# A four-layer convolution and pooling trunk on eight cores: banks of one output chunk, places of two convolutions, and the order of loads and norms at the start

## The chip, the cores and the metric

The kernel runs on the 8 cores of one Trainium2 chip, two dies of four cores. Every core runs the same program on its own part of the sequence, with no exchange. The metric is the device time of the slowest core, in microseconds. In texts below, TensorE is PE in the profile, VectorE is DVE, ScalarE is ACT, GpSimd is POOL and SyncE is SP.

## The reference

Four layers `x <- x + Mixer(RMSNorm(x))`, convolution and pooling in turn, on x of 2 x 16384 x 1024, then a last RMSNorm:

```python
def conformer_conv_branch(h, w_in, dw, dw_b, ln_g, ln_b, w_out):
    a, b, z = jnp.split(jnp.einsum('bsd,de->bse', h, w_in), 3, axis=-1)
    u = a * jax.nn.sigmoid(b)
    u = lax.conv_general_dilated(u, dw[:, None, :], (1,), [(CONV_WIDTH - 1, 0)], ...,
                                 feature_group_count=CONV_INNER) + dw_b     # 31 taps, causal
    u = layernorm(u, ln_g, ln_b)
    u = jax.nn.silu(u) * jax.nn.silu(z)
    return jnp.einsum('bse,ed->bsd', u, w_out)

def multiscale_pool_branch(h, w_in, w_grp, b_grp, scale, w_out):
    u, z = jnp.split(jnp.einsum('bsd,de->bse', h, w_in), 2, axis=-1)
    # per group g of 256 channels: causal mean over w = 2, 4, 8, 16, minus u, times w_grp[g]
    y = (jnp.concatenate(outs, axis=-1) + b_grp) * scale
    return jnp.einsum('bse,ed->bsd', y * jax.nn.silu(z), w_out)
```

## The kernel before

A core takes 4096 positions and a halo of 128, in NT = 3 parts of 1408 positions. `g` counts 4 layers x 3 parts = 12 stages; an even `g` is a convolution layer (six of them, called layers one to six here: g = 0, 2, 4, 6, 8, 10), an odd one a pooling layer. Channels are on partitions, eight tiles `e` of 128; the positions of a part are three column groups `c` of 512, 512 and 384. A product is eight matmuls into one PSUM bank. In part 0 the first group of a layer is narrower (480 down to 400 columns).

A convolution layer goes, on TensorE: products b and a of all (e, c), between them convolution `conv(g, e, part)` of tile e in three parts of 48 small matmuls into banks 3 to 6; then 24 products z, between whose first ones stand convolutions 6 and 7 and the sums `stat(g, e)` for the LayerNorm; then 24 output products `proj_o(g, c, e)`. A convolution's banks are emptied by VectorE (`evict_v`), squared by ScalarE (`square_v`), and summed by `stat`; when all eight are, `stat_join`, `ln_rows` and `rows` make the LayerNorm's row values. Those of column groups 0 and 2 stand in banks 3 and 4, of group 1 in banks 5 and 6. VectorE applies them, `scale` and `shift` on pairs of tiles (12 per layer, counted by `v_n2`); ScalarE applies silu, GpSimd multiplies by silu(z) (`gate`), and the output product reads it. VectorE's `add` adds an output product to x. In its program the additions of chunk 0 stand between the shifts of group 2, two behind each:

```python
                        shift(g, c, i)
                        if c == 2:
                            add(g, 0, 2 * i)
                            add(g, 0, 2 * i + 1)
```

Each engine runs its instructions in the order in which the program writes them, and waits on counting semaphores. The PSUM banks of the products are given out beforehand by `_ring`: it takes the bank that follows the last given one in a list, or the list's first if the last one is not in it; `free_bank` makes a product wait until what was in its bank before has been read. WIDE is banks 0 to 4, SMALL banks 0 to 2.

At the start x comes in on SyncE's queue in six pieces, and weights and two sets of constant matrices, PM, on GpSimd's. The norm of column group c needs `strips` (sums of squares), `root` on ScalarE, `low` on VectorE (writes hlq), `spread` on TensorE with the spread matrices of PM, and `norm` on VectorE, eight tiles.

## Time and profile before

| | |
|---|---|
| median of 3 runs | 1887.98 us (1887.1 to 2125.1) |
| the profiled execution | 1888.54 us, span 1887.2 us |
| spans of the 8 cores | 1879.1 to 1887.2 us |
| TensorE busy | 1775.6 us, 94% |
| VectorE, ScalarE, GpSimd busy | 1131.4, 798.7, 447.2 us |
| mean granted TensorE clock | 0.985 |

The profile is of the slowest core, core 4. The time of the execution is a little more than the span from its first to its last instruction.

### The profile page before, as it was taken

The page shows a single profiled execution, that of the slowest core. Times are in us where ns is not written, and L with a number is a line of the kernel's source. Part 1 is how long each engine was busy: PE and PEld are TensorE (multiplying, and loading weights), DVE is VectorE, ACT ScalarE, POOL GpSimd, SP SyncE. Part 2 cuts the span into 40 slices and gives each one's busy share as a digit, 9 for nine tenths or more (in the row PEclk, how much of TensorE's full clock was granted, in tenths as well). Part 3 has the DMA queues.
Part 4 walks back from the last instruction along what each step waited for, and adds up shares of the span by engine and source line. Part 5 has one row for each costly group of instructions (what it writes and reads, how often), then busy time and mean ns, then how long its engine had stood idle before and what let it go on. Part 6 is the DMA issues. An engine that isn't in the chain of part 4 may idle for free.

```text
span 1887.2 us, 45813 instructions; the slowest of 8 cores (1879.1 to 1887.2 us)
## 1 busy us (share of the span) xinstructions
PE 1775.6 (94%) x17177; PEld 900.5 (48%) x17324; DVE 1131.4 (60%) x1808; ACT 798.7 (42%) x1417; POOL 447.2 (24%) x509
## 2 busy tenths in 40 slices
PE   3999999999999999999999999999999999989996
PEld 1544445554455544444554444554444455444453
DVE  2334796533788742768642378774276864337875
ACT  5224544322665422553332366552255333236433
POOL 2122501122511022620102261102263010225000
PEclk9999999999999999999999999999999999999998
DMA  9675405286622258820525742325882051561223
GB/s 215 120 137 114 79 12 90 51 157 132 171 46 59 43 138 190 235 46 1 79 48 105 160 119 45 64 38 143 196 234 46 1 79 38 111 132 46 46 35 123
DMA packets 122951, 185.30 MB, mean 98 GB/s; under 512 B 13968, under 2 KB 73616, under 8 KB 118896
## 3 DMA queue, kind: packets, MB, share of 16 engines
q0 software_dynamic: 52032, 116.33, 33.0%
q1 hardware_dynamic: 64368, 60.77, 11.8%
q10 hardware_dynamic: 6336, 5.26, 0.9%
q8 instruction: 144, 2.36, 0.6%
q14 instruction: 71, 0.58, 0.1%
HBM read 208.49 MB, written 20.97 MB: 122 GB/s over the span
## 4 chain that ended last, share of the span: by engine, by line
PE 86%; DVE 5%; issue 4%; DMA 3%; ACT 2%; SPq 0%; POOL 0%; DVEq 0%; ACTq 0%; POOLq 0%
PE ps L579 22%; PE ps L449 22%; PE ps L542 22%; PE ps L559 11%; PE ps L472 5%; DMA x<-x 2%; PE ps L415 1%; PE ps L485 1%; DMA wr<-w 1%; PE ps L528 1%; DVE tmp L1097 1%; DVE slot L988 1%; PE ps L435 1%; DVE phases L1014 1%; ACT L685 0%
## 5 line engine op out<-in xcount | busy, mean ns | idle before, releaser
L542 PE MATMUL ps<-slot,wr 128*128 128x512 bf16 (+4 forms) x2272 | 478.3, 359 | 4.5 <-issue 2.8
L449 PE MATMUL ps<-slot,wr 128*128 128x512 bf16 (+3 forms) x2238 | 465.1, 361 | 15.9 <-issue 6.5
L449 PEld LDWEIGHTS ps<-slot,wr 128*128 128x128 bf16 x2304 | 217.6, 98 | 236.7 <-issue 35.1
L542 PEld LDWEIGHTS ps<-slot,wr 128*128 128x128 bf16 x2304 | 222.6, 98 | 222.8 <-issue 13.8
L1289 POOL DMA_DIRECT2D wr<-w x308 | 166.2, 553 | 669.7 <-PE ps L559 362.5
L1001 DVE SCALAR_TENSOR_TENSOR phases<-tmp,ps 128x512 bf16<-128x512 f32 (+2 forms) x144 | 91.7, 636 | 337.3 <-PE ps L449 263.2
L758 ACT ACTIVATE slot<-ps 128x512 bf16<-128x512 f32 (+4 forms) x288 | 159.2, 553 | 282.0 <-PE ps L542 278.8
L579 PE MATMUL ps<-vreg,wr 128*128 128x512 bf16 (+3 forms) x1152 | 240.4, 369 | 20.0 <-DVE x L1182 20.0
L1182 DVE TENSOR_TENSOR x<-x,ps 128x512 f32<-128x512 f32 (+1 forms) x288 | 179.0, 626 | 118.3 <-PE ps L579 116.4
L1300 POOL TENSOR_TENSOR cw<-band,prm_sb 128x1152 bf16<-128x1152 f32 x48 | 104.8, 2189 | 609.7 <-PE ps L472 601.9
L745 ACT ACTIVATE tmp<-ps 128x512 f32<-128x512 f32 (+2 forms) x144 | 80.2, 557 | 397.1 <-PE ps L449 379.5
L559 PE MATMUL ps<-slot,wr 128*128 128x512 bf16 (+3 forms) x1120 | 243.5, 357 | 1.9 <-ACT slot L758 0.2
L579 PE MATMUL ps<-slot,wr 128*128 128x512 bf16 (+2 forms) x1135 | 225.7, 356 | 1.5 <-issue 1.0
L703 ACT ACTIVATE sq<-x 128x512 bf16<-128x512 f32 (+5 forms) x312 | 165.8, 576 | 142.1 <-DVE x L1182 129.0
L579 PEld LDWEIGHTS ps<-vreg,wr 128*128 128x128 bf16 x1152 | 113.6, 100 | 137.1 <-issue 36.6
L559 PEld LDWEIGHTS ps<-slot,wr 128*128 128x128 bf16 x1152 | 111.4, 98 | 107.6
L579 PEld LDWEIGHTS ps<-slot,wr 128*128 128x128 bf16 x1152 | 111.0, 98 | 106.2
L1315 POOL TENSOR_TENSOR vreg<-vreg,slot 128x1024 bf16<-128x1024 bf16 (+3 forms) x72 | 137.3, 1938 | 97.4 <-ACT vreg L808 97.4
L988 DVE SCALAR_TENSOR_TENSOR slot<-x,prm_sb,ps 128x512 bf16<-128x512 f32 (+5 forms) x240 | 152.4, 688 | 7.6 <-PE ps L435 7.6
L1014 DVE TENSOR_TENSOR phases<-ps,prm_sb 128x1408 bf16<-128x1408 f32 (+2 forms) x48 | 76.5, 1594 | 91.4 <-PE ps L472 81.9
L472 PE MATMUL ps<-phases,cw 32*32 32x352 bf16 (+2 forms) x6912 | 110.5, 313 | 13.4 <-DVE phases L1014 11.2
L817 ACT ACTIVATE vreg<-ps 128x512 bf16<-128x512 f32 (+3 forms) x144 | 79.4, 551 | 100.3 <-PE ps L559 100.0
(79 smaller groups left out, 1328.3 us busy)
## 6 DMA issues: line engine op xcount, KB each, us to landing
wr<-w POOLq DMA_DIRECT2D x308, 256.0 KB, 7.7
wr<-wps POOLq DMA_DIRECT2D x48, 256.0 KB, 6.6
vreg<-phases SPq DMA_DIRECT2D x128, 88.0 KB, 6.6
phases<-phases SPq DMA_DIRECT2D x120, 88.0 KB
x<-x POOLq DMA_DIRECT2D x8, 1024.0 KB, 21.9
phases<-x SPq DMA_DIRECT2D x6, 1024.0 KB, 16.8
out<-x POOLq DMA_DIRECT2D x6, 1024.0 KB, 6.0
out<-x POOLq DMA_DIRECT2D x6, 768.0 KB, 6.1
```

What stands on the lines that cost most here:

```text
L449: mm = q.matmul(out=o[:, lo:N[c]], lhsT=wr[:, w, k * 128:k * 128 + 128], rhs=hn(g, c)[:, k, lo:], start=(k == 0), stop=(k == NQ - 1))
L472: mm = q.matmul(out=ps[3 + r][32 * c:32 * c + 32, lo:S], lhsT=cw[w][32 * r:32 * r + 32, c * NJ + i, :], rhs=uph[w][32 * r:32 * r + 32, c, ...
L542: mm = q.matmul(out=o[:, lo:N[c]], lhsT=wr[:, w, k * 128:k * 128 + 128], rhs=hn(g, c)[:, k, lo:], start=(k == 0), stop=(k == NQ - 1))
L559: mm = q.matmul(out=o[:, lo:N[c]], lhsT=wr[:, wslot(g, "U", 4 * h + k // 2), at:at + 128], rhs=hn(g, c)[:, k, lo:], start=(k == 0), stop=( ...
L579: mm = q.matmul(out=out, lhsT=wr[:, w, k * 128:k * 128 + 128], rhs=rhs, start=(k == 0), stop=(k == NQ - 1))
L703: q.activation(out=sq[:, e, lo:N[c]], in_=x_for(t, L, c, e)[:, lo:], func=AF.Square).then_inc(a_sq, 1)
L758: q.activation(out=o, in_=src, func=AF.Silu).then_inc(a_sz, 1)
L988: q.scalar_tensor_tensor(out=o, in0=x_for(t, L, c, k)[:, lo:], scalar=pcol(P_GAIN + L * 8 + k), in1=root, op0=ALU.mult, op1=ALU.mult).then ...
L1182: q.tensor_tensor(out=x[:, lo:], in0=x[:, lo:], in1=o[:, lo:], op=ALU.add).then_inc(v_x, 1)
L1289: q.dma_start(out=wr[:, n % NS, :], in_=piece).then_inc(d_w[n % NS], 16)
L1300: q.tensor_tensor(out=cw[w][:].rearrange("r g (c i) -> r g c i", i=P), in0=band[w][:].rearrange("r (g i) -> r g i", i=P).unsqueeze(2) .to_ ...
L1315: q.tensor_tensor(out=v, in0=v, in1=z, op=ALU.mult).then_inc(g_gate, 1)
```

## The change

Three things. The first output chunk of convolution layers takes its banks from the list (0, 1, 2, 5, 6); a product whose bank is 5 waits until VectorE has done the last shift of column group 1, and the next layer's first spread, which uses bank 5 or 6, waits for the chunk's last addition. Convolution 6 stands behind z product 0 and its parts 1 and 2 behind product 1, where they stood ahead of product 0 and behind it; convolution 7's parts stand behind products 3, 4 and 4 in place of 2, 3 and 4; stat 5 and stat 6 stand one product later. And at the start the spread matrices are loaded ahead of all weights, the gates of GpSimd's loads change, and VectorE does the norms of groups 1 and 2 ahead of the gate products of the second and third pair.

```diff
@@ _make_ring
-                _ring(SMALL if is_conv(g) else WIDE, "o", g, c, e)
+                _ring(WIDE if not is_conv(g) else SMALL if c else (0, 1, 2, 5, 6), "o", g, c, e)
@@ spread, on TensorE
+                if c == 0 and L in (1, 3):
+                    q.wait_ge(v_x, EVICT[("o", NLAY * t + L - 1, 0, 7)])
@@ proj_o, on TensorE
+                if is_conv(g) and c == 0 and BANK[PLACE[("o", g, c, e)]] == 5:
+                    q.wait_ge(v_n2, 12 * conv_no(g) + 8)
@@ convolution layer, on TensorE
-                    conv(g, 6, 0)
                     for i in range(24):
...
                         if i == 0:
+                            conv(g, 6, 0)
+                        if i == 1:
                             conv(g, 6, 1)
                             conv(g, 6, 2)
                             stat(g, 5)
-                        if 2 <= i < 5:
-                            conv(g, 7, i - 2)
+                        if i == 3:
+                            conv(g, 7, 0)
                         if i == 4:
+                            conv(g, 7, 1)
+                            conv(g, 7, 2)
+                        if i == 5:
                             stat(g, 6)
@@ the same on ScalarE
                         if i == 2:
-                            square_v(g, 6)
...
+                        if i == 3:
+                            square_v(g, 6)
@@ g == 0, on VectorE
                             if i == 0:
                                 low(0, 0, 1)
+                                norm(0, 0, 1)
                             if i == 1:
-                                norm(0, 0, 1)
                                 low(0, 0, 2)
-                            if i == 2:
                                 norm(0, 0, 2)
@@ start, on GpSimd
-            load_ab(0, 0)
             q.dma_start(out=PM[:, PM_SPREAD:NPM], in_=pm_d[:, PM_SPREAD:NPM]).then_inc(d_pma, 16)
+            load(0, "A", 0, 1)
             q.wait_ge(d_x[0][0], 16)
+            load(0, "A", 0, 0)
+            q.wait_ge(d_x[0][1], 16)
             load_ab(0, 1)
-            q.wait_ge(d_x[0][1], 16)
             q.dma_start(out=PM[:, 0:PM_SPREAD], in_=pm_d[:, 0:PM_SPREAD]).then_inc(d_pm, 16)
```

What the bank list gives cannot be read from the diff. On TensorE, the start of the first output product of layer five (g = 8), whose rows read vreg; before:

```order
L579 MATMUL ps<-vreg,wr 128x512 [waits d_w16,a_sz,g_gate]
L579 MATMUL ps<-vreg,wr 128x512
L579 MATMUL ps<-vreg,wr 128x512 [waits g_gate]
L579 MATMUL ps<-vreg,wr 128x512
L579 MATMUL ps<-vreg,wr 128x512 [waits g_gate]
```

The same place on TensorE in the changed kernel:

```order
L583 MATMUL ps<-vreg,wr 128x512 [waits d_w16,v_n2,g_gate]
L583 MATMUL ps<-vreg,wr 128x512
L583 MATMUL ps<-vreg,wr 128x512 [waits g_gate]
L583 MATMUL ps<-vreg,wr 128x512
L583 MATMUL ps<-vreg,wr 128x512 [waits g_gate]
```

The wait for the shifts (v_n2) stands at the first product, where there was one for a z product's reader (a_sz). Then, on TensorE, from the second output product on; before:

```order
L579 MATMUL ps<-vreg,wr 128x512 [waits d_w17,a_sz]
L579 MATMUL ps<-vreg,wr 128x512 x7
L579 MATMUL ps<-vreg,wr 128x512 [waits d_w0,a_sz]
L579 MATMUL ps<-vreg,wr 128x512 x7
L579 MATMUL ps<-vreg,wr 128x512 [waits d_w1,v_x]
L579 MATMUL ps<-vreg,wr 128x512 x7
```

And on TensorE from the second output product on in the changed kernel:

```order
L583 MATMUL ps<-vreg,wr 128x512 [waits d_w17]
L583 MATMUL ps<-vreg,wr 128x512 x7
L583 MATMUL ps<-vreg,wr 128x512 [waits d_w0,a_sz]
L583 MATMUL ps<-vreg,wr 128x512 x7
L583 MATMUL ps<-vreg,wr 128x512 [waits d_w1,a_sz]
L583 MATMUL ps<-vreg,wr 128x512 x7
L583 MATMUL ps<-vreg,wr 128x512 [waits d_w2,a_sz]
L583 MATMUL ps<-vreg,wr 128x512 x7
L583 MATMUL ps<-vreg,wr 128x512 [waits d_w3,v_n2,v_x]
L583 MATMUL ps<-vreg,wr 128x512 x7
```

The first wait for an addition (v_x) moved from the fourth product to the sixth.

On TensorE, in the same layer, behind z product 0 (rows that read slot0 are z products, those that read cw are convolution parts, those that read PM are stats); before:

```order
L542 MATMUL ps<-slot0,wr 128x512 [waits d_w8,v_u]
L542 MATMUL ps<-slot0,wr 128x512 x7
L472 MATMUL ps<-phases,cw0 32x352 x96
L485 MATMUL ps<-phases,PM 32x352 [waits a_vsq]
L485 MATMUL ps<-phases,PM 32x352 x7
L542 MATMUL ps<-slot0,wr 128x512 [waits d_w9,a_tanh]
L542 MATMUL ps<-slot0,wr 128x512 x7
L542 MATMUL ps<-slot0,wr 128x512 [waits d_w10,v_u]
L542 MATMUL ps<-slot0,wr 128x512 x7
L472 MATMUL ps<-phases,cw1 32x352 [waits d_uph1,a_head,g_cw,v_ph]
```

And in the changed kernel, on TensorE, right behind z product 0:

```order
L474 MATMUL ps<-phases,cw0 32x352 [waits d_uph0,a_head,g_cw,v_ph]
L474 MATMUL ps<-phases,cw0 32x352 x47
L544 MATMUL ps<-slot0,wr 128x512 [waits d_w9,a_tanh]
L544 MATMUL ps<-slot0,wr 128x512 x7
L474 MATMUL ps<-phases,cw0 32x352 x96
L487 MATMUL ps<-phases,PM 32x352 [waits a_vsq]
L487 MATMUL ps<-phases,PM 32x352 x7
L544 MATMUL ps<-slot0,wr 128x512 [waits d_w10,v_u]
L544 MATMUL ps<-slot0,wr 128x512 x7
L544 MATMUL ps<-slot0,wr 128x512 [waits d_w11,a_sz]
L544 MATMUL ps<-slot0,wr 128x512 x7
L474 MATMUL ps<-phases,cw1 32x352 [waits d_uph1,a_head,g_cw,v_ph]
```

Convolution 6's first part, with its wait for VectorE's eviction (v_ph), moved from ahead of z product 0 to behind it, and the rest of it, stat 5 and the first part of convolution 7 one product down.

On VectorE at the start (rows that write slot are norms, those that write phases are gate products); before:

```order
L1001 SCALAR_TENSOR_TENSOR phases<-tmp,ps 128x4x120 [waits a_tanh,m_p]
L974 SCALAR_TENSOR_TENSOR hlq<-hiq,prm_sb,rq 128x128 [waits a_r]
L1001 SCALAR_TENSOR_TENSOR phases<-tmp,ps 128x4x120 [waits a_tanh,m_p]
L988 SCALAR_TENSOR_TENSOR slot<-x,prm_sb,ps 128x512 [waits m_spread]
L988 SCALAR_TENSOR_TENSOR slot<-x,prm_sb,ps 128x512 x7
L974 SCALAR_TENSOR_TENSOR hlq<-hiq,prm_sb,rq 128x96 [waits a_r,m_spread]
```

And in the changed kernel, on VectorE:

```order
L1010 SCALAR_TENSOR_TENSOR phases<-tmp,ps 128x4x120 [waits a_tanh,m_p]
L983 SCALAR_TENSOR_TENSOR hlq<-hiq,prm_sb,rq 128x128 [waits a_r]
L997 SCALAR_TENSOR_TENSOR slot<-x,prm_sb,ps 128x512 [waits m_spread]
L997 SCALAR_TENSOR_TENSOR slot<-x,prm_sb,ps 128x512 x7
L1010 SCALAR_TENSOR_TENSOR phases<-tmp,ps 128x4x120 [waits a_tanh,m_p]
L983 SCALAR_TENSOR_TENSOR hlq<-hiq,prm_sb,rq 128x96 [waits a_r,m_spread]
```

The norm of column group 1 moved from behind the second gate product to ahead of it.

## Rows read from the trace of the kernel before

**Rows 1.** The page, its first lines: busy time, share of the span and instructions.
```profile
...
span 1887.2 us, 45813 instructions; the slowest of 8 cores (1879.1 to 1887.2 us)
...
PE 1775.6 (94%) x17177; PEld 900.5 (48%) x17324; DVE 1131.4 (60%) x1808; ACT 798.7 (42%) x1417; POOL 447.2 (24%) x509
...
```

**Rows 2.** The waits of TensorE: us in total, times, longest us.
```profile
...
PE ps L579 <- DVE x L1182: 20.0, 6, 4.2
PE ps L472 <- DVE phases L1014: 11.2, 6, 2.0
...
```

**Rows 3.** TensorE's timeline in the fifth convolution layer, z stretch.
```profile
...
1354.49 0.78 PE L472 MATMUL ps<-phases,cw 32*32 32x352 bf16 x48 [1.88 <-DVE phases L1014]
...
1359.33 0.48 PE L485 MATMUL ps<-phases,PM 128*32 128x352 bf16 x8 [1.01 <-ACT phases L799]
...
1368.66 0.79 PE L472 MATMUL ps<-phases,cw 32*32 32x352 bf16 x48
...
```

**Rows 4.** VectorE's timeline in the same stretch.
```profile
...
1352.72 1.62 DVE L1014 TENSOR_TENSOR phases<-ps,prm_sb 128x1408 bf16<-128x1408 f32 x1 [0.16 <-PE ps L472]
...
```

**Rows 5.** Windows, convolution 5's end to 7's: us; busy PE, PEld, DVE, ACT, POOL; PEclk; DMA.
```profile
...
440.30:457.80 17.50, 13.92 (x344) 7.48 (x348) 3.67 (x4) 5.26 (x9) 3.27 (x3) 0.90 0.48 107
...
1043.30:1061.60 18.30, 14.82 (x336) 7.05 (x344) 3.25 (x2) 5.98 (x10) 4.33 (x5) 0.91 0.58 120
1352.60:1369.50 16.90, 13.38 (x338) 6.72 (x344) 3.25 (x2) 5.63 (x8) 4.86 (x6) 1.00 0.82 183
...
sum 104.30, PE 84.25 PEld 42.32 DVE 20.64 ACT 33.97 POOL 24.92; mean PE 14.04 PEld 7.05 DVE 3.44 ACT 5.66 POOL 4.15
```

**Rows 6.** TensorE's timeline in the fifth convolution layer, end of z and output chunk 0.
```profile
...
1399.76 2.76 PE L542 MATMUL ps<-slot,wr 128*128 128x384 bf16 x16
1402.36 5.34 PE L579 MATMUL ps<-vreg,wr 128*128 128x512 bf16 x24
1410.73 13.50 PE L579 MATMUL ps<-vreg,wr 128*128 128x512 bf16 x54 [3.03 <-DVE x L1182]
```

**Rows 7.** VectorE's timeline there.
```profile
...
1407.04 1.21 DVE L1097 TENSOR_TENSOR tmp<-tmp,ps 128x1024 f32<-128x1024 f32 x1
...
1409.90 1.28 DVE L1182 TENSOR_TENSOR x<-x,ps 128x512 f32<-128x512 f32 x2
...
```

**Rows 8.** Windows of output chunk 0: us; PE busy (x), PEclk, DMA share, GB/s.
```profile
...
497.60:507.30 9.70, 9.69 (x41) 0.71 0.25 46
...
1402.60:1410.70 8.10, 5.10 (x24) 1.00 0.99 340
1410.70:1421.20 10.50, 10.47 (x41) 0.84 0.45 122
...
sum 109.60, PE 89.58; mean PE 7.47
```

**Rows 9.** The timeline of the start, all engines.
```profile
...
19.66 0.34 DVE L974 SCALAR_TENSOR_TENSOR hlq<-hiq,prm_sb,rq 128x120 bf16<-128x120 bf16 x1 [15.58 <-ACT rq L717]
...
23.47 0.56 PE L435 MATMUL ps<-hlq,PM 128*128 128x120 bf16 x4 [5.22 <-DMA PM<-pm]
...
36.52 1.76 ACT L703 ACTIVATE sq<-x 128x384 bf16<-128x384 f32 x4 [0.25 <-DMA x<-x]
...
38.42 0.53 PE L415 MATMUL ps<-sq,ones 128*32 128x96 bf16 x32 [1.56 <-ACT sq L703]
...
40.91 5.35 DVE L988 SCALAR_TENSOR_TENSOR slot<-x,prm_sb,ps 128x512 bf16<-128x512 f32 x8
...
42.46 7.45 PE L449 MATMUL ps<-slot,wr 128*128 128x512 bf16 x15 [3.51 <-DVE slot L988]
...
```

**Rows 10.** A window of the start, third projection pair; columns as in rows 5.
```profile
...
42.40:49.90 7.50, 7.00 (x19) 2.06 (x20) 4.09 (x7) 2.08 (x3) 0.00 (x0) 0.54 1.09 169
...
```

**Rows 11.** GpSimd's loads of late z weights, fifth layer: issue, then us to landing.
```profile
...
1355.56 2.13 POOL L1289 DMA_DIRECT2D wr<-w  x4
...
wr<-w POOLq DMA_DIRECT2D x1, 256.0 KB, 7.7
```

## The prediction

> **What bounds the kernel now.** I read the page first: TensorE is busy 94% of 1887.2 us [rows 1], so only its idle time and its time at half clock can be won. The waits of TensorE alone give the list [rows 2]. The longest repeated one is the output product waiting for VectorE's addition to x (20.0 us in six waits, one per convolution layer), then the convolution waiting for VectorE's eviction (11.2 us in six), then one of 5.2 us for the spread matrices at the start [rows 9]. Timelines of one convolution layer, the fifth (g = 8), show what stands behind the first two; five others repeat it.
>
> In the z stretch [rows 3] convolution 6 starts 1.88 us late, because VectorE still evicts convolution 5 (1.62 us, begun at 1352.72) [rows 4]; 1.01 us more are lost at stat 5, whose square waits on ScalarE for the first z product. From the end of convolution 5 to that of convolution 7 it is 16.9 us, of which TensorE works 13.38 at full clock. In the fourth (from 1043.30) and second layer (from 440.30) the same stretch takes 18.3 and 17.5 us, and the granted clock is 0.91 and 0.90 [rows 5]: part of it ran at 1.2 instead of 2.4 GHz.
>
> In the output stretch [rows 6] the z products end at 1402.52; three output products (24 matmuls, 5.2 us) fill the three banks, and then TensorE waits 3.03 us, until 1410.73, for the first addition. VectorE is the cause [rows 7]: it ends the last shift of column group 1 at 1408.25 and the first addition at about 1410.6. After the wait the clock is at half for a third of the stretch (0.84 of 10.5 us, so 3.4 us, costing 1.7; 0.71 of 9.7 us in the second layer: 5.6 us at half, costing 2.8) [rows 8]; that layer's wait was the longest, 4.2 [rows 2]. The rest of TensorE's day is dense; a microsecond won there is won at the end.
>
> **Part 1, convolutions 6 and 7 at later z groups.** No instruction is added. The first z product now stands ahead of convolution 6. Eight matmuls of 512 columns take 1.73 us (5.34 us for 24, of which 0.16 overlaps what was before [rows 6]); the wait was 1.88, so 0.15 is left in the four layers of full width; in the first two a weight fold of 0.55 stands there too and nothing is left. Stat 5 comes after the second z product, so its square has 1.7 us more than it lacked: the 1.01 goes. Convolution 7 stands behind one more z product, and parts 1 and 2 of it together, so it still ends behind the fifth z product, and the LayerNorm chain that hangs on it (eviction, square, stat 7, sums, rows) starts from an earlier time with the same distance to the products behind. So the stretch becomes 16.84 - 1.88 - 1.01 + 0.15 = 14.1 us in layer five, 14.2 with the 0.1 below, and, with the time at half clock taken out (0.91 of 18.3 us is 3.3 us at half, 1.65 lost), about the same in layers three, four and six; 448 and 400 columns instead of 512 give 13.1 and 12.5 in the first two. That is 82.4 against 104.3 for the six stretches together [rows 5]: **22 us less**. Ends: 18, if a new small wait comes in each layer or the clock still drops there now and then, and 25. The next thing late is the fifth z weight: GpSimd issues it at 1355.56 and it lands 7.7 us later, at 1363.3 [rows 11]. It is now wanted at 1352.6 + 0.15 + four parts of convolution (3.1) + stat 5 (0.4) + four products (6.9) = 1363.1; before, two waits and one part more stood ahead, 3.7 us. I put 0.1 per layer on it.
>
> **Part 2, five banks for the first output chunk.** Banks 5 and 6 hold the row values of column group 1 until VectorE's last shift of that group, so whoever writes bank 5 first waits for 1408.25, not for 1410.6: 2.35 us less. But a ring goes on from the bank it last gave out. Following it, the first bank of the chunk is 5 in layers one, three and five (5, 6, 0, 1, 2 ...), second in layer two (2, 5, 6 ...), third in layers four and six (1, 2, 5, 6 ...). The wait therefore stands ahead of zero, one or two products where it stood behind three. From the end of z to the end of the eighth product:
> - layers three and five: 5.85 us of wait (1408.25 - 1402.52 and 0.12 until TensorE starts) and 8 x 1.73 = 13.8: 19.7, against 16.9 now (5.2 + 3.0 + 8.65), both without clock loss. Layer one with 448 columns: 5.85 + 8 x 1.51 = 17.9;
> - layer two: 5.85 + 7 x 1.35 = 15.3;
> - layers four and six: 5.85 + 6 x 1.73 = 16.2.
>
> The clock loss behind a wait is read from rows: 1.7 behind 3.03 us, 2.8 behind 4.2, and behind the 3.51 us at 42.46 in the start [rows 9] it was 0.54 of 7.5 us [rows 10], 3.4 lost. For an idle time of 5.85 I take 2.6 (ends 1.7 and 3.4), for the 4.5 of layer two 2.5, and for the 2.4 of layers four and six 0.9 (ends 0 and 1.7). Sum: 20.5 + 2 x 22.3 + 17.8 + 2 x 17.1 = 117.1 against 109.6 [rows 8]: **7.5 us more** (ends +2 and +12). The new wait of the spread for the eighth addition costs nothing: it is issued four products into group 1, some 8 us behind that addition. VectorE stands at its first addition while TensorE is late in layers one, three and five; behind it are queued the shifts of group 2, whose gates are wanted 13 us later.
>
> The Trainium skill (TensorE: Matmul & The Clock Gate, "Why this matters for your kernels") advises against idle gaps between bursts of matmuls, since the clock falls back behind them. The rows above agree, by 1.7 to 3.4 us; taken as a rule for every one of the six waits it is the third rival below.
>
> **Part 3, the start.** Now the sum of squares is ready as hlq at 20.0, but the spread waits until 23.47 for its matrices, third in GpSimd's queue [rows 9]. As first in the queue they land in the place of the first weights; those move to second place, before the 21.4 at which the first normed tile is ready (20.1, 0.6 for the spread, 0.67 for a tile). That alone is 3.4 us. It is then lost again: chunk 2 of x lands no earlier (ScalarE's last squares start at 36.52 behind it), and the third strip sum stays at 38.42. What then counts is VectorE's order: the norm of chunk 1 stood behind the second gate product, which waits for a tanh behind those squares, and ran from 40.91; now it can start at about 34, right behind its spread. So TensorE goes on at 39.0 and not at 42.46: 3.5 us. It also no longer follows the norm's pace (0.66 us a tile): 16 matmuls, 12 at half clock (0.43) and 4 at full, end at 45.0, against 49.9. The norm of chunk 2 follows at 45.9 to 49.6 and the first projection on it ends 5 us earlier than now. **5.0 us less**, with ends 3.4 and 7. The pieces later in both queues keep their order.
>
> **Sum.** 1888.5 (the profiled execution) - 22 + 7.5 - 5.0 = 1869.0. The median of the runs shown is 0.6 lower, so 1868.
>
> **The rivals.**
> - *The clock holds.* Losses stay at their low ends, 1.7 behind the long waits and none behind 2.4: 1863. For: during the wait itself the clock still reads 1.00 [rows 8]. Against: longer idle has cost more each time.
> - *Z weights late.* If each convolution layer waits 1.5 to 2 us on the fifth or sixth z weight, 8 to 10 us come back: 1878. For: the margin is 0.2 us, and the z products now run faster than the queue. Against: the batch is issued 0.53 us apart, the products that use it need 1.73 and more each.
> - *Every wait costs in full*, two at 2.4 us included, 3.4 us each: the chunk sum is 125.4, the time 1877.
> - *The change doesn't do what it says in the z stretch*: the LayerNorm chain, not convolution 6, sets the z stretch's end, and its wait grows by what is won: 1891. Against: in layer five the end of z follows the end of convolution 7 (1369.45) by 33.1 us, and those are products and rows, whose order behind it is not changed.
> - *Slower than before.* Where bank 5 comes first, the clock stays at half for the whole chunk: 8 products at 3.46 are 27.7, with the wait 33.5, 14.9 more than now in two layers and 12.6 in the first, so 42.4 in place of 10.5. The time is 1900. It decides from 9 us of clock loss per such layer; the rows show at most 3.4.
>
> **How the numbers follow.** Forecast 0.68; clock holds 0.12; z weights late 0.08; every wait in full 0.06; z gain lost 0.04; slower mechanism 0.02. The forecast's own ends (18 to 25, 2 to 12, 3.4 to 7) would give 1858 to 1879 if all fell on one side, 1861 to 1877 as they are likelier to mix; with the rivals on both sides the range of 8 in 10 is 1860 to 1878. A change of 2%, about what a measurement of this kernel can tell from none, is 38 us: below 1850 needs more than every idle microsecond named here (0.03), above 1926 needs the last rival and more (0.02); within it is 0.95.
>
> **What would show it.** The convolution's wait for VectorE falls from 11.2 to under 1.5 us; the stretch from convolution 5 to 7 is 14 us and its clock 1.00. The output product waits for the shift, not for the addition: 5.8 us at the very start of the chunk in layers one, three and five, 4.5 in two, 2.4 in four and six. The spread starts at about 20.5, the third projection pair at 39. I am wrong if the z weights' landing shows up as TensorE's releaser, if the clock behind the 5.8 us waits is at full, or if the first bank is another one.

## The result, and the profile after

The changed kernel takes 1880.0 us, the median of six runs, for 1888.7 before on the same chip; the ratio is 0.9957 with an interval of 0.9938 to 0.9976. That is some 8 us less where 20 were forecast, and outside the range. Some executions are disturbed and several per cent longer; the ratios, by which the kernels are compared below, leave those out.

The profiled execution took 1885.43 us, 5 us more than the next of the four others that count (1877.3 to 1880.2), so its rows show more loss than the median has. All rows of after in this section are of its slowest core, 6. The first lines of the page, beside [rows 1]:

```profile
span 1884.0 us, 45966 instructions; the slowest of 8 cores (1867.0 to 1884.0 us)
...
PE 1791.0 (95%) x17324; PEld 899.4 (48%) x17324; DVE 1131.9 (60%) x1808; ACT 799.4 (42%) x1417; POOL 447.2 (24%) x509
```

TensorE's waits, beside [rows 2] (engine and line <- who released it: us in total, times, longest):

```profile
PE ps L583 <- DVE tmp L1106: 27.4, 6, 6.0
...
PE ps L474 <- issue: 9.7, 9, 2.6
...
PE ps L544 <- DVE rr L1035: 1.3, 2, 0.8
```

The output product (now line 583) waits for the shift, 27.4 us for 20.0, as the forecast said. The convolution (now line 474) no longer waits for VectorE at all. In its place stands a line that the forecast hadn't: 9.7 us in nine pieces ended by "issue", that is, by nothing that another engine did. The windows from convolution 5 to 7, beside [rows 5], show where the gain stayed away (us; PE, PEld, DVE, ACT, POOL busy; granted clock, DMA share, GB/s):

```profile
131.91:146.28 14.37, 12.94 (x341) 6.68 (x342) 3.80 (x4) 5.49 (x9) 3.26 (x3) 1.00 0.63 131
434.10:450.59 16.49, 13.72 (x341) 7.31 (x342) 3.70 (x4) 5.21 (x9) 3.28 (x3) 0.90 0.55 112
732.86:749.82 16.96, 13.95 (x337) 6.75 (x338) 3.25 (x2) 5.98 (x10) 4.87 (x6) 1.00 0.87 181
...
sum 93.78, PE 82.03 PEld 40.31 DVE 20.69 ACT 33.92 POOL 24.95; mean PE 13.67 PEld 6.72 DVE 3.45 ACT 5.65 POOL 4.16
```

93.8 us in all on this core, where 82.4 was forecast. The third window closes with the timeline of TensorE, beside [rows 3]:

```profile
742.65 0.79 PE L474 MATMUL ps<-phases,cw 32*32 32x352 bf16 x48
743.77 1.89 PE L544 MATMUL ps<-slot,wr 128*128 128x512 bf16 x8 [0.34 <-DMA wr<-w]
745.59 1.09 PE L474 MATMUL ps<-phases,cw 32*32 32x352 bf16 x75
749.31 0.48 PE L474 MATMUL ps<-phases,cw 32*32 32x352 bf16 x21 [2.63 <-issue]
```

Of the 96 matmuls of convolution 7's last two parts, 75 run, TensorE stands still for 2.63 us, and 21 follow. No wait is written there. The windows of output chunk 0, beside [rows 8], end of z to end of the eighth product, layers one, four and five, and the wait for the shift in layer five:

```profile
178.98:199.89 20.91, 14.94 (x65) 0.84 0.43 102
1091.89:1109.98 18.09, 15.66 (x65) 0.91 0.50 116
1398.75:1420.77 22.02, 16.05 (x65) 0.84 0.62 191
```

```profile
1404.72 17.55 PE L583 MATMUL ps<-vreg,wr 128*128 128x512 bf16 x71 [5.99 <-DVE tmp L1106]
```

And the start, beside [rows 9]:

```profile
18.75 0.56 PE L437 MATMUL ps<-hlq,PM 128*128 128x120 bf16 x4 [2.01 <-DVE hlq L983]
...
37.55 0.83 PE L415 MATMUL ps<-sq,ones 128*32 128x96 bf16 x32 [5.88 <-ACT sq L711]
38.31 6.22 PE L451 MATMUL ps<-slot,wr 128*128 128x512 bf16 x16
```

Where the time went, as means of the windows of all eight cores, before and after: start to convolution 5 of layer one 138.1 and 131.5 us; the six stretches from convolution 5 to 7 103.1 and 93.0; the six from there to the end of z 196.1 and 197.8; the six output chunks 108.0 and 117.1; everything else 1 us more. The recorded texts below say 93.8 and 116.9, the means of the six cores whose record is complete.

**Where the pauses stand.** The page's list of queues names a queue "instruction" with 144 packets and 2.36 MB, 16 KB each. TensorE's sequencer has 36,872 instructions in the trace, just over 144 blocks of 256. I numbered them and looked at each idle time over 0.25 us that "issue" ended: on the six cores with a full record these pauses stand at number 187 or 188 of 256, with few exceptions (two cores of each run lack 147 records and were left out). Core 6 has nine, all in the six stretches or within 0.5 us of one; the other 135 block ends have none. The packets of that queue tell more. The block before the pause at 749.31 us was entered at 742.66; the next packet started only at 746.91 and had landed at 747.79. All 44 pauses of the changed kernel on these cores ended 2.2 to 3.4 us after the start of such a packet; at the block ends without a pause the packet had started 6.6 us before, as the median. I call the sum of these pauses the block-end pauses: 3.2 us per core before, 10.4 after. So theory F: the stream of instructions arrives block by block, and in the z stretch a block is used up before the next is there.

### The profile page after: what moved, and what is told of

It reads as the page before. It is cut to its first block, busy times and chain, and to the rows that moved or that the text cites. A ratio compares the mean times of both kernels' runs of the same rounds, so it can differ in the third digit from the quotient of the medians.

```text
span 1884.0 us, 45966 instructions; the slowest of 8 cores (1867.0 to 1884.0 us)
## 1 busy us (share of the span) xinstructions
PE 1791.0 (95%) x17324; PEld 899.4 (48%) x17324; DVE 1131.9 (60%) x1808; ACT 799.4 (42%) x1417; POOL 447.2 (24%) x509
## 3 DMA queue, kind: packets, MB, share of 16 engines
q8 instruction: 144, 2.36, 0.5%
## 4 chain that ended last, share of the span: by engine, by line
PE 90%; DVE 3%; issue 3%; DMA 2%; ACT 1%; SPq 0%; DVEq 0%; POOL 0%; ACTq 0%; POOLq 0%
PE ps L451 24%; PE ps L583 24%; PE ps L544 21%; PE ps L561 11%; PE ps L474 5%; DMA x<-x 2%; PE ps L415 1%; PE ps L487 1%; PE ps L530 1%; PE ps L437 1%; ACT L693 0%; PE ps L518 0%; DVE tmp L1106 0%; DMA wr<-w 0%; DVE slot L997 0%
## 5 line engine op out<-in xcount | busy, mean ns | idle before, releaser
L544 PE MATMUL ps<-slot,wr 128*128 128x512 bf16 (+4 forms) x2304 | 483.2, 358 | 2.8 <-DVE rr L1035 1.3
L451 PE MATMUL ps<-slot,wr 128*128 128x512 bf16 (+3 forms) x2304 | 476.4, 362 | 2.7 <-DVE slot L997 1.0
L583 PE MATMUL ps<-vreg,wr 128*128 128x512 bf16 (+3 forms) x1152 | 241.8, 371 | 27.4 <-DVE tmp L1106 27.4
L561 PE MATMUL ps<-slot,wr 128*128 128x512 bf16 (+3 forms) x1152 | 247.5, 358 | 0.0
L816 ACT ACTIVATE vreg<-tmp,prm_sb 128x512 bf16<-128x512 f32 (+3 forms) x144 | 105.0, 761 | 41.0 <-DVE tmp L1106 41.0
```

Of the source, the lines that this page charges most:

```text
L451: mm = q.matmul(out=o[:, lo:N[c]], lhsT=wr[:, w, k * 128:k * 128 + 128], rhs=hn(g, c)[:, k, lo:], start=(k == 0), stop=(k == NQ - 1))
L544: mm = q.matmul(out=o[:, lo:N[c]], lhsT=wr[:, w, k * 128:k * 128 + 128], rhs=hn(g, c)[:, k, lo:], start=(k == 0), stop=(k == NQ - 1))
L561: mm = q.matmul(out=o[:, lo:N[c]], lhsT=wr[:, wslot(g, "U", 4 * h + k // 2), at:at + 128], rhs=hn(g, c)[:, k, lo:], start=(k == 0), stop=( ...
L583: mm = q.matmul(out=out, lhsT=wr[:, w, k * 128:k * 128 + 128], rhs=rhs, start=(k == 0), stop=(k == NQ - 1))
L816: q.activation(out=v_ch[:, e, :, S0[c] + lo:S0[c] + LEN[c]], in_=src, func=AF.Silu, bias=pcol(P_LNB + j * 8 + e), scale=pcol(P_LNG + j * 8 ...
```

## The experiments

The table gathers the runs: ratio to before with its interval, then of one profiled execution each the mean over all cores of the six stretches from convolution 5 to 7 and of the six first output chunks, and the mean over the six fully recorded cores of the block-end pauses. e7 and e11 are the changed kernel with work appended behind its end, and stand here up to that end: they are two more executions of the very same instructions, on two different chips.

```
run                       ratio  interval         stretches  chunks 0  block-end pauses
before                    1                        103.1      108.0      3.2
the changed kernel        0.9957 0.9938 to 0.9976   93.0      117.1     10.4
e7 up to its end                                    89.8      116.7      7.5
e11 up to its end                                   90.0      116.5      7.5
e1_z_alone                0.9931 0.9914 to 0.9947   88.9      106.7      6.4
e2_banks_alone            1.0039 1.0024 to 1.0054  102.3      116.4      3.1
e3_start_alone            0.9967 0.9953 to 0.9981  103.1      107.3      1.9
e4_shift_64               0.9934 0.9919 to 0.9948   87.3      116.5      6.1
e5_parts_singly           1.0058 1.0041 to 1.0076  102.6      117.0      3.9
e6_banks_late             0.9809 0.9788 to 0.9830   88.3       85.1      5.5
e8_z_and_start            0.9909 0.9892 to 0.9927   89.0      107.0      6.0
e9_fold_first             0.9814 0.9800 to 0.9827   91.4       85.1      9.6
e10_halves                0.9803 0.9790 to 0.9817   88.6       85.1      4.1
e12_fold_first_shift      0.9794 0.9779 to 0.9809   87.2       85.1      5.9
e13_light_transfers       0.9887 0.9872 to 0.9902   80.1      115.0      0.7
e14_halves_shift          0.9800 0.9786 to 0.9813   89.6       85.1      5.9
e15_late_banks_alone      0.9886 0.9868 to 0.9904  102.2       85.1      3.3
e16_store_later           0.9795 0.9781 to 0.9808   88.0       85.1      4.2
```

The first rows set the scale for all that follows. The same instructions gave 93.0, 89.8 and 90.0 us in the stretches and 10.4, 7.5 and 7.5 us of pauses, so a difference of 3 us between two profiled executions tells nothing by itself about their kernels.

### The three parts alone

e1, e2 and e3 are the kernel before with one part of the change's diff each; e8 is the changed kernel without the five banks.

> The kernel before with the part on the convolution alone (convolutions 6 and 7 at other z groups, the square of block 6 one group later); banks and start as before. Theory F (instruction fetch): with three convolution parts next to each other TensorE uses up a block of 256 instructions in less time than the next one takes to arrive, and part of the gain of the moved convolutions is given back in short idle times inside the convolutions: the six stretches from the end of convolution 5 to the end of convolution 7 take 93 to 96 us in all (before 103.1 as mean of the cores), the kernel 7 to 10 us less than before. Rival D (the forecast's own sum was right for this part, and the two other parts spoilt it): the stretches take 82 to 86 us, the kernel 18 to 22 us less.

> The kernel before with the five banks of the output product's first chunk alone. If the parts of the change add up, the first chunks take 117 us in all for 108 before and the kernel 8 to 10 us more than before. Rival: the loss in the first chunk exists only since the moved convolutions made the normalization's rows come at another time; then the kernel stays within 3 us of before.

> The kernel before with the start alone (spread matrices loaded first, block 0's weights in two steps, norms of the first tile one group sooner). The forecast's term is 5.0 us less; the trace of the changed kernel says 6.8 us less up to the end of convolution 5 of layer one. Rival: the weights loaded later show up as waits behind the first products, under 2 us of gain.

> The changed kernel without the five banks (the parts on the convolution and on the start). By the single parts (0.9931 and 0.9967 of before) 1869.5 us; by the changed kernel less the 8.9 us of its first chunks 1871. Theory F lets the stretches differ from those of the convolution's part alone by a few us, since its output products hold six waits fewer than the changed kernel, which moves all later block ends: 84 to 94 us.

In ratios the parts give -13 us, +7.4 and -6.2 (0.69%, 0.39%, 0.33% of 1888.6); their sum is -11.8, the changed kernel -8.1; e8 with -17.2 is at 1871.4, the 1871 expected. The banks' part and the start are the forecast's terms, 7.5 and 5.0, within their intervals. The convolution's part is not: -13 for 22. It came out between theory F's numbers and rival D's, with 88.9 us in the stretches. In the changed kernel TensorE had the same work in the same order there, and took 93.0 with 4.0 us more of pauses. It has six instructions more, waits of the output products, so its blocks end elsewhere; but its own instructions gave 89.8 and 90.0 in e7 and e11, so that the six make a difference is not shown.

### Is it the place or the number?

```diff
             q.wait_ge(g_const, 1)
+            for _ in range(64):
+                q.matmul(out=ps[4][0:32, 0:32], lhsT=ones[:], rhs=ones[:], start=True, stop=True)
```

> The changed kernel with 64 matmuls more (128 instructions of TensorE, with their weight loads) in the time in which TensorE waits for its first inputs; the kernel leaves out nothing, and the extra results are read by nobody. Theory F: the idle times that no engine's release ends sit where the instruction's number in TensorE's stream passes a multiple of 256, so against the changed kernel they move to work that stands 128 instructions earlier in the program, and the single stretches change by up to 2 us each, up or down, with a sum of 88 to 97 us. Rival P (place: the convolution itself, its weights of 32 columns or its reads, makes the gap): each gap stays at its matmul of the convolution, and each stretch within 0.3 us of the changed kernel's.

The pause of layer three on core 2, in place of that at 749.31 on core 6 above:

```profile
742.39 0.35 PE L474 MATMUL ps<-phases,cw 32*32 32x352 bf16 x11
744.39 1.18 PE L474 MATMUL ps<-phases,cw 32*32 32x352 bf16 x85 [1.64 <-issue]
```

It stands behind 11 matmuls of the same 96, where it stood behind 75: exactly the 64 that were added. The other pauses moved as well and all stand at number 187 or 188 again. Place is refuted as the cause, number shown. The sum of the stretches is 87.3, just under theory F's 88, and the ratio is 0.23% lower. That the idle matmuls made the kernel faster is not shown: the intervals of the two ratios overlap, and beside 89.8 and 90.0 in e7 and e11 the 87.3 is within the scatter.

### How fast do instructions arrive?

```diff
             spread(NT - 1, 4, 2)
+            for many, cols in ((1024, 32), (512, 64), (512, 128)):
+                for _ in range(many):
+                    q.matmul(out=ps[4][0:32, 0:cols], lhsT=ones[:], rhs=sq[:, 0, 0:cols], start=True, stop=True)
```

> The changed kernel with matmuls appended behind its last one, whose results nobody reads: 1024 of 32 columns, 512 of 64 and 512 of 128, each with its weight load, so 8, 4 and 4 blocks of 256 instructions. Theory F: blocks of the first kind take what the arrival of instructions takes, 4 to 6 us each (32 to 48 us in all), those of 64 columns the same (16 to 24 us), those of 128 columns about 7 us each by their own columns (27 us). Rival P (instructions arrive as fast as TensorE takes them): 2.0 to 2.6 us a block (16 to 21 us in all), then 14 us and 27 us.

TensorE's timeline on core 4, then windows of four blocks of 32 columns, four of 64 and four of 128:

```profile
1869.23 2.58 PE L689 MATMUL ps<-sq,ones 128*32 128x32 bf16 x90
1874.34 3.52 PE L689 MATMUL ps<-sq,ones 128*32 128x32 bf16 x128 [2.52 <-issue]
1879.45 3.35 PE L689 MATMUL ps<-sq,ones 128*32 128x32 bf16 x128 [1.59 <-issue]
1883.20 3.35 PE L689 MATMUL ps<-sq,ones 128*32 128x32 bf16 x128 [0.39 <-issue]
```

```profile
1883.20:1898.18 14.98, 13.40 (x513) 13.07 (x513) 0.00 (x0) 0.00 (x0) 0.00 (x0) 1.00 0.02 4
1902.87:1917.97 15.10, 15.09 (x519) 14.99 (x515) 0.00 (x0) 0.00 (x0) 0.00 (x0) 1.00 0.03 5
1917.97:1946.80 28.83, 28.75 (x518) 28.58 (x514) 0.00 (x0) 0.00 (x0) 0.00 (x0) 1.00 0.01 2
```

After each 128 matmuls of 32 columns, 256 instructions with their weight loads, there is a pause. With no other transfer running a block of 32 columns takes 3.75 us, of which 3.35 are the matmuls; both expectations missed the size, F with 4 to 6 and its rival with 2.0 to 2.6. The blocks of 64 columns take 3.8 us with no pause, where F said 4 to 6 and the rival 3.5; those of 128 take 7.2 us. The block that began beside the last stores of the output (until about 1877) took 5.1. So without other traffic the arrival is hardly a limit. The Trainium skill (Runtime: NRT & Kernel Launch, "Instruction fetch mechanics") says that an engine's instructions come in blocks of 256, the next one fetched while the current one is executed, and that the crossing is mostly hidden. In the window of 128 columns the trace agrees; in the z stretch, with 2.63 us of pause at one crossing, it doesn't, and the measurement decides.

> As e7_fetch_rate, with 18 weight pieces of 256 KB loaded by GpSimd's queue while the appended matmuls run. In e7_fetch_rate a block of 32-column matmuls took 3.5 to 3.8 us with no other transfer running and about 5.1 us while output was still being stored. If other traffic delays the instructions (theory T), the blocks that lie beside the loads take 4.5 to 7 us and those behind them 3.5 to 3.8 again. Rival: the 5.1 us belonged to the beginning of the dense matmuls; then only the first two blocks are long and all later ones 3.5 to 3.8 us, loads or not.

```diff
+            q.wait_ge(m_spread, len(SUMS))
+            for k in range(NS):
+                q.dma_start(out=wr[:, k, :], in_=w_d[k]).then_inc(d_w[k], 16)
```

TensorE's timeline on core 7:

```profile
1875.54 3.50 PE L689 MATMUL ps<-sq,ones 128*32 128x32 bf16 x128 [2.25 <-issue]
1883.40 3.57 PE L689 MATMUL ps<-sq,ones 128*32 128x32 bf16 x128 [4.36 <-issue]
1890.16 3.56 PE L689 MATMUL ps<-sq,ones 128*32 128x32 bf16 x128 [3.19 <-issue]
1897.75 3.53 PE L689 MATMUL ps<-sq,ones 128*32 128x32 bf16 x128 [4.03 <-issue]
1905.33 3.57 PE L689 MATMUL ps<-sq,ones 128*32 128x32 bf16 x128 [4.05 <-issue]
1909.90 5.28 PE L689 MATMUL ps<-sq,ones 128*32 128x32 bf16 x192 [0.99 <-issue]
```

Beside weight loads the same blocks start 6.8 to 7.9 us apart (1875.54, 1883.40, 1890.16 ...), and as soon as the loads end, at about 1908, the pauses fall under 1 us and the blocks to 3.5 and 3.7 us. The packet itself takes 0.9 to 1.8 us in both; it starts late. In e7's quiet part it starts 1.1 to 1.6 us after the block before it was entered (1883.20, packet 1884.39), here, while the loads run in full, 4.3 to 5.5 us after (1875.54, packet 1881.08), as in the z stretch at 742.66 (4.3 us). Theory T is shown, at the upper edge of its numbers and beyond.

### Is it the transfers in the z stretch itself?

```diff
+                if src == "w" and key[1] == "Z" and is_conv(key[0]):
+                    q.dma_start(out=wr[:, n % NS, 0:64], in_=piece[:, 0:64]).then_inc(d_w[n % NS], 16)
...
+                if (c, i) == (2, 1):
+                    q.dma_start(out=o[:, :, 0:16], in_=x_sb[c][:, 4 * i:4 * i + 4, 0:16]).then_inc(d_o[c][i], 16)
```

> The changed kernel, but of each z weight piece of a conv layer only the first 64 of 1024 columns are loaded (16 KB for 256), and of the store that POOL issues beside convolution 7 in layers three and five (the last half of the tile's third chunk) only 16 columns of each block; so this kernel leaves out part of the z weights and of the output. The instructions of TensorE are the same. Theory T (other transfers delay the instructions): the pauses at block ends fall from 10.4 us a core to under 4, the six stretches from 93.8 to 84 to 88 us, most in layers three and five. Rival R (rate alone): the pauses stay within 2 us of 10.4 and the stretches above 91.

The windows of layers three and four and the sum, core 4, for the changed kernel's above:

```profile
727.42:740.86 13.44, 13.39 (x337) 6.56 (x338) 3.25 (x2) 5.89 (x10) 5.09 (x6) 1.00 0.40 90
1033.38:1047.04 13.66, 13.61 (x337) 6.55 (x338) 3.25 (x2) 5.98 (x10) 4.34 (x5) 1.00 0.37 88
...
sum 80.10, PE 78.55 PEld 39.84 DVE 20.70 ACT 33.82 POOL 25.38; mean PE 13.09 PEld 6.64 DVE 3.45 ACT 5.64 POOL 4.23
```

The instructions and their order are those of the changed kernel; only bytes are gone, and with them the right values. The DMA share of layer three's stretch falls from 0.87 to 0.40, TensorE is busy 13.39 of 13.44 us, and the pauses are gone: 0.7 us a core for 10.4. The stretches take 80.1 us, below even theory T's 84 to 88; rate alone is refuted. All eight cores lie between 79.8 and 80.4, far outside the scatter of the same instructions above. This closes the cause: a dense run of small matmuls **and** transfers beside it. Which of the two transfers matters more, and what delays the packet, stays open.

### Spreading the parts

```diff
-                        if i == 0:
-                            conv(g, 6, 0)
...
+                        if i < 6:
+                            conv(g, 6 + i // 3, i % 3)
```

> The changed kernel with the six parts of convolutions 6 and 7 one behind each of the z products 0 to 5, never two next to each other (statistics of block 5 behind product 2, of 6 behind 6, of 7 behind 8, join behind 9; ScalarE's square of block 7 one group later). Theory F: 112 instructions of TensorE per 2.8 us leave a block of 256 instructions 6.3 us, about what the arrivals in the trace of the changed kernel need, so the idle times at the block ends shrink from 1.4 us per stretch to under 0.5. The stretch now holds the z products 0 to 4 before the last part, one more than before (2.05 us), so less the idle it takes 15.0 to 15.7 us, and what counts is the sum from the end of convolution 5 to the end of the z products: 285 to 288 us for 291.6 in the changed kernel. Rival (fetch not the limit): the sum stays within 1.5 us of 291.6. Rival L: the layer normalization, which starts about 1 us later, shows up as later rows and an output product that waits 1 us more per layer.

The pauses did fall, to 3.9 us, and the kernel became some 19 us slower than the changed one. The sum to the end of z is 306 us, not 285 to 288. Rival L was right and larger than it said. On core 4 the rows of the LayerNorm wait 15.0 us in all for 4.7, and then the clock drops; the window behind one such wait of 2.55 us:

```profile
PE ps L518 <- DVE hl L1071: 15.0, 6, 2.6
```

```profile
1382.34:1399.60 17.26, 17.26 (x105) 0.90 1.01 288
```

In the changed kernel the same work behind a wait of 0.84 us has a clock of 1.00 and takes 15.64 us (core 0). So 10.3 us of wait, and 1.6 us of half clock in this layer, which would be 10 if the six are alike; another 3.1 us is the fold's eviction, which stands behind block 6's on VectorE (4.4 us for 1.3).

In e10 the middle parts stand inside z products instead, and nothing ends later:

```diff
-                        proj_z(g, c, e)
+                        proj_z(g, c, e, {1: (6, 1), 4: (7, 1)}.get(i))
```

> As e9_fold_first, with the middle parts of convolutions 6 and 7 put into the middle of z products 1 and 4 (behind their fourth matmul), so that no two parts stand next to each other and all end at the same z product as before. Theory F: the instructions are asked for more evenly (96 in 1.8 us in place of 192 in 1.5 us), and the pauses at the block ends, 5.5 us a core in the whole kernel, shrink by 1 to 3 us. Rival: the arrival takes 4 us or more whatever the last microsecond asked for, so that only the sum of instructions between two z products 4 apart counts: under 1 us of change.

> The kernel with the late banks (run e6_banks_late), and VectorE evicts the last fold product ahead of the convolution's block 6 in layers one and three. The z product behind the fold then no longer waits 0.8 and 0.5 us for that eviction: 1.3 us less, if nothing else is late there. Rival: block 6's eviction comes 0.5 us later and the convolution 7 waits for it; then no change.

e9 is e6 with `evict_fold(g, 15)` ahead of `evict_v(g, 6)`. It took the fold's wait away and gained nothing (0.9814 for 0.9809): the pauses rose from 5.5 to 9.6 us with the same stream. The same instructions differed by 2.9 us from one execution to another above, so how much of the rise belongs to the edit stays open. Against e9, e10 more than halves the pauses (4.1) and is 2 us faster, as F said, but the intervals of the two ratios overlap and e6 has 5.5 without the halves: a gain from them is not shown.

### The banks in another order

```diff
-                _ring(WIDE if not is_conv(g) else SMALL if c else (0, 1, 2, 5, 6), "o", g, c, e)
+                _ring(WIDE if not is_conv(g) else SMALL if c or e < 3 else (e + 2,) if e < 5 else
+                      (BANK[PLACE[("o", g, 0, e - 5)]],), "o", g, c, e)
```

> The changed kernel with another order of banks in the first chunk: banks 5 and 6 go to products 3 and 4, and each of products 5 to 7 takes the bank of the product five before it. Theory B (the forecast's working of that chunk: product 0 or 1 in bank 5 waits for the last shift that reads bank 5): products 3 and 4 come 6 us later and wait for nothing, the later ones wait under 1 us; six first chunks take 101 to 105 us for 116.9, the kernel 10 to 14 us less than the changed one. Rival: VectorE's additions set the pace with five banks in any order; then the chunks take 108 us as before and the kernel 7 to 9 us less.

The changed kernel waited in this chunk for 5.99 us, at its start. Here, in layer five on core 5, three products run and then one small wait stands; the window of the chunk is below it:

```profile
1375.85 5.34 PE L584 MATMUL ps<-vreg,wr 128*128 128x512 bf16 x24
1381.90 9.47 PE L584 MATMUL ps<-vreg,wr 128*128 128x512 bf16 x42 [0.70 <-DVE tmp L1107]
```

```profile
1376.03:1390.70 14.67, 13.96 (x64) 6.00 (x62) 14.08 (x18) 10.57 (x17) 14.67 (x14) 1.00 0.84 259
```

The chunk takes 14.67 us for 22.02, at full clock: 85.1 us in all six, 32 less than in the changed kernel, where 12 to 16 were expected. Beside core 6 of the changed kernel (119.4 us, TensorE busy 92.1) core 5 has 21 us less of waiting and 13 us less of busy time for the same products (79.1): with the long waits all of the half clock goes too, which I had not counted. The kernel is some 28 us faster than the changed one.

> The kernel before with the late banks alone (convolution, start as before). If the parts add up: the first chunks take 85.1 us as in e6_banks_late for 108.0 before, the kernel 20 to 24 us less, 1865 to 1869 us. Rival: without the moved convolutions the layer normalization ends later against TensorE's work and the bank-5 product waits: 95 us or more in the first chunks.

Alone it gives 0.9886, 21.5 us, with the same 85.1: as expected.

### The last ones

> As e9_fold_first with 64 matmuls more (128 instructions) in TensorE's first waiting time. Theory F: the pauses move to work 128 instructions earlier; single stretches change by up to 2 us each and the kernel by up to 4 us, up or down. Rival P: within 0.5 us of e9_fold_first in each stretch.

> e10_halves with 64 matmuls more in the first waiting time. e10_halves came to 0.9803 of before, the same shift took e9_fold_first from 0.9814 to 0.9794. If block ends fall better there too, 0.978 to 0.980; they may as well fall worse, by up to 2 us.

> e10_halves, but in layers three and five the store of the last half of the tile's output (768 KB) is issued after convolution 7's eviction in place of beside convolution 7; nothing is left out. Theory T: the pauses of these two layers' stretches fall by 0.5 to 1 us each, the kernel by 1 to 2 us, if the output weights that now stand behind that store are not late. Rival R: no change in those stretches. Rival W: the output weights or the reload come later and the first output product waits for them, 1 to 5 us more a layer.

The shift goes with 0.2% less beside e9 (e12) and with nothing beside e10 (e14), both within the intervals. In e16 the pauses of layer three fall from 0.7 to 0.2 us, those of layer five stay at 0.5; the same instructions gave 2.6, 1.5 and 1.2 us in layer three in three executions of the changed kernel, so theory T is not shown here, and the ratio, 0.9795 for 0.9803, is within the intervals too. Rival W's late weights did not cost anything that the ratio shows. The lowest ratios, e12 and e16, are 2.1% under before (some 1850 us) and 1.6% under the changed kernel; among the six versions with late banks and moved convolutions none is shown to be the best.

## Why the prediction was wrong

- **Part 1, convolutions 6 and 7: the failed step**, "22 us less". What it said of the waits held: the wait for the eviction went from 11.2 us to nothing, stat 5's wait too, and without pauses the stretches take 80.1 us, 2.3 under the 82.4 forecast. What it took for granted was that a dense stretch runs as its durations add up. Measured: 93.0 as mean of the cores (89.8 and 90.0 in two other executions of the same instructions), 10 to 13 us less than before; alone the part gives 13. In the profiled execution 10.4 us of pauses stand at block ends where 3.2 stood before, and in some layers half clock follows (0.90 in layer two on core 6). The trace of before could have warned: its page has the same queue of instructions, and on core 7 the convolution has four pauses ended by "issue":

```profile
PE ps L472 <- issue: 7.3, 4, 2.4
```

  That "a new small wait comes in each layer" was an end of the term, 18 us; that wait was not thought of as instructions, and the loss went past it. The fold's eviction, which the sum did not hold, cost 1.3 us; a late z weight 0.3 us in layer three, half of what the text gave for all six layers.
- **Part 2, the banks: right.** First banks, waits (5.99 us in layer five for 5.85; 27.4 in all, the forecast's six make 26.9) and clock: 117.1 for 117.1; the part alone +7.4 for 7.5. The term of 0.9 us for layers four and six stood between two ends, 0 and 1.7, and both happened: behind the same wait of 2.43 us the chunk took 18.1 us in ten of the sixteen cases (eight cores, two layers) and 16.4 in six.
- **Part 3, the start: right, a little small.** The spread starts at 18.75 for 20.5, the third pair at 38.31 for 39.0; 6.6 us to convolution 5 and 6.2 in the ratio of the part alone, for 5.0.
- **The rivals.** None of them happened. The lost gain was given to late z weights (8 to 10 us) at 0.08; the size was about right and the mechanism another. The LayerNorm chain did not set the end here, but e5 shows that 2 us later it does.
- **The sum.** With 93.0 for 82.4 the forecast would have read 1879, beside 1880.0 measured. That closeness is in part luck: with 89.8 or 90.0 it would have read 1875 to 1876, and the z products behind convolution 7, which the forecast put at no change, took 1.7 us more (196.1 to 197.8), for a reason that stays open.

## What to carry to other kernels

Where an engine runs many short instructions back to back, count instructions as well as microseconds: number them, see where multiples of 256 fall, and look at what other transfers run there; less traffic there helps (e13). That long instructions between the short ones help was not shown by itself. Before a difference of a few microseconds between two traces is given to an edit, profile the same kernel again: here the same instructions differed by 3 us in six short stretches. With more banks, first give out those that are free now, and put a bank that is still read at the place in the order where its reader is done. A wait's price is its length plus what the clock loses behind it, so taking the last wait of a stretch away can give more than its microseconds.

## What the runs showed of the hardware

- Blocks of 256 TensorE instructions, 32-column matmuls with their weight loads, follow each other in 3.75 us with no other transfer beside them (e7, core 4), and in 6.8 to 7.9 us beside a queue of 256 KB weight loads (e11, core 7).
- The packet that brings a block took 0.9 to 1.8 us in both; it started 1.1 to 1.6 us after the block before was entered with no other transfer (e7, 32-column blocks), and 4.3 to 5.5 us after beside the loads (e11).
- 64 idle matmuls at the start moved a pause from behind 75 of 96 matmuls to behind 11 of the same 96 (e4).
- With most bytes of the transfers beside them gone, the same instructions had 0.7 us of pauses a core in place of 7.5 to 10.4 (e13; the changed kernel, e7, e11).
- A wait of 0.84 us left the granted clock at 1.00 behind it, one of 2.55 us was followed by a window at 0.90 (e5), and the chunk behind 0.70 us stayed at 1.00 (e6). Behind the same wait of 2.43 us a chunk ran at 1.00 in layer four and had 0.91 in layer six of the same core (e13, core 4): 16.41 and 18.09 us.
